# A decoder layer's gates kept as tanh of half the projection, with the one and the half folded into later instructions

**Profiler page.** One profiled execution on the slowest core, in us unless ns is written; L12 is line 12 of the kernel. 1 busy time (PEld: TensorE's weight loads), 2 busy tenths in 40 slices (PEclk: granted clock), 3 DMA queues, 4 the chain that ended last, 5 costly groups with the idle time before them and its releaser, 6 DMA issues.

```text
span 2822.1 us, 45367 instructions; the slowest of 8 cores (2800.6 to 2822.1 us)
## 1 busy us (share of the span) xinstructions
PE 2354.3 (83%) x13976; PEld 1169.4 (41%) x13976; DVE 1211.7 (43%) x2452; ACT 919.6 (33%) x2194; POOL 391.7 (14%) x815
## 2 busy tenths in 40 slices
PE   3999697898899989989889876777688689797996
PEld 1445343344444444444445432334243344344453
DVE  2334143454463464463454333433543543654442
ACT  1122121343343353453354367423031122123210
POOL 1010110110110111014344111211000000000100
PEclk9999899899999999999999998898789899898998
DMA  7989987544554434438668683477758633643432
GB/s 148 171 155 209 222 236 172 185 146 140 178 162 141 163 133 157 164 105 206 150 140 176 183 243 125 141 195 172 213 128 189 229 127 130 215 165 105 172 120 90
DMA packets 108821, 465.64 MB, mean 165 GB/s; under 512 B 21456, under 2 KB 34384, under 8 KB 73136
## 3 DMA queue, kind: packets, MB, share of 16 engines
q1 hardware_dynamic: 68192, 317.60, 33.0%
q0 software_dynamic: 40400, 145.15, 27.1%
HBM read 470.30 MB, written 102.31 MB: 203 GB/s over the span
## 4 chain that ended last, share of the span: by engine, by line
PE 55%; DMA 19%; issue 7%; ACT 7%; DVE 7%; SPq 3%; POOL 1%; DVEq 0%; ACTq 0%; POOLq 0%
PE ps L1311 22%; PE ps L1331 15%; DMA arena<-w_gu 5%; DMA wscr<-arena 4%; PE ps L1347 3%; ACT arena L1609 2%; PE ps L2472 2%; DMA o_kv<-arena 2%; DVE arena L1653 2%; PE ps L2429 2%; DMA arena<-wscr 2%; PE ps L1297 1%; DMA arena<-w_d 1%; PE ps L1445 1%; DVE arena L1770 1%
## 5 line engine op out<-in xcount | busy, mean ns | idle before, releaser
L1311 PE MATMUL ps<-arena 128*128 128x512 bf16 x4224 | 981.8, 390 | 85.1 <-DMA arena<-w_gu 51.2
L1311 PEld LDWEIGHTS ps<-arena 128*128 128x128 bf16 x4224 | 414.7, 100 | 578.9 <-issue 144.6
L1331 PE MATMUL ps<-arena 128*128 128x512 bf16 x2200 | 497.4, 386 | 13.5 <-DMA arena<-w_d 13.3
L1669 DVE SCALAR_TENSOR_TENSOR arena<-arena,ps 128x512 f32<-128x512 f32 x264 | 181.2, 686 | 495.0 <-ACT arena L1522 495.0
L1522 ACT ACTIVATE arena<-ps 128x512 f32<-128x512 f32 x264 | 158.2, 600 | 554.8 <-PE ps L1311 544.3
L1331 PEld LDWEIGHTS ps<-arena 128*128 128x128 bf16 x2200 | 215.4, 99 | 272.1 <-issue 32.9
L1653 DVE SCALAR_TENSOR_TENSOR arena<-arena 128x1024 bf16<-128x1024 f32 (+1 forms) x136 | 173.6, 1280 | 220.0 <-POOL arena L1854 219.7
L1609 ACT ACTIVATE arena<-ps,arena 128x256 bf16<-128x256 f32 x384 | 176.5, 474 | 218.7 <-DVE arena L1770 218.5
L1675 DVE TENSOR_TENSOR arena<-ps,arena 128x512 bf16<-128x512 f32 x264 | 182.2, 690 | 72.2 <-PE ps L1311 63.1
L1509 ACT ACTIVATE arena<-arena 128x1024 bf16<-128x1024 f32 x136 | 143.3, 1055 | 170.5 <-DVE arena L2666 57.1
L1852 POOL TENSOR_SCALAR arena<-arena 128x1 f32<-128x1 f32 x136 | 26.1, 192 | 1068.4 <-ACT arena L1509 1061.0
(11 more groups left out here) (216 smaller groups left out, 2331.3 us busy)
## 6 DMA issues: line engine op xcount, KB each, us to landing
arena<-wscr SPq DMA_DIRECT2D x171, 1024.0 KB, 5.8
wscr<-arena SPq DMA_DIRECT2D x42, 1024.0 KB, 11.8
arena<-w_gu POOLq DMA_DIRECT2D x33, 1024.0 KB, 14.3
arena<-hs SPq DMA_DIRECT2D x30, 512.0 KB, 13.5
arena<-wscr SPq DMA_DIRECT2D x18, 768.0 KB, 5.1
arena<-w_d POOLq DMA_DIRECT2D x12, 1024.0 KB, 12.7
arena<-xo SPq DMA_DIRECT2D x17, 512.0 KB, 13.1
hs<-arena POOLq DMA_DIRECT2D x17, 512.0 KB, 7.7
```

What stands on the lines that cost most here:

```text
L1311: ins = e.matmul(self.ps[f.i][:, 0:512], lhsT=wv[:, w, k, col], rhs=self.uT1[:, k, 0:512], start=(k == 0), stop=(k == 7))
L1331: ins = e.matmul(self.ps[f.i][:, :], lhsT=self.hT[:, s.f0 + k, x * 128:(x + 1) * 128], rhs=wv[:, k, :], start=(s.part == 0 and k == 0), st ...
L1669: e.scalar_tensor_tensor(out=t[:, 0:512], in0=t[:, 0:512], scalar=1.0, in1=self.ps[g.i][:, :], op0=ALU.add, op1=ALU.mult).then_inc(self.fr ...
```

**Timings so far.**

| what | value |
|---|---|
| time, median of 3 runs (lowest, highest) | 2821.05 us (2819.35, 2857.18) |
| span of the profiled execution, slowest core (all cores) | 2822.1 us (2800.6 to 2822.1) |
| TensorE matmul busy | 2354.3 us, 83% |
| VectorE busy | 1211.7 us, 43% |
| ScalarE busy | 919.6 us, 33% |
| GpSimd busy | 391.7 us, 14% |
| ACT_TABLE_LOAD on ScalarE | 45, 1283 ns each |
| gate passes of 128x512 (Sigmoid), 64 | 593 to 597 ns each |
| feed-forward Tanh of 128x512 | 600 ns each |

**Reference program.**

```python
z = rmsnorm(h, mix_norm) @ w_in          # [q_A k_A v_A q_B k_B v_B g_a g_b]
branch_a = o_a @ w_branch_a              # (tokens, 512) @ (512, 1024)
branch_b = o_b @ w_branch_b              # (tokens, 256) @ (256, 1024)
h = h + (sigmoid(g_a) * branch_a + sigmoid(g_b) * branch_b) @ w_out
```

**Modification.** The gate passes compute tanh(g / 2). Since sigmoid(g) = (1 + tanh(g / 2)) / 2, the product with the branch becomes (gate + 1) * branch, in one scalar_tensor_tensor, and the sum that enters the output projection is twice as large. The residual addition of that projection multiplies by 0.5 as it adds; that of cross attention stays. The plan, the buffers, the matmuls and the transfers are the same.

```diff
@@ -2541,10 +2541,10 @@
             e.wait_ge(self.s_sgs[s.n % 4], 16 * (s.n // 4))
         e.wait_ge(self.full[f.i], f.k)
         if s.w < 2:
-            e.activation(out=g[:, s.w * tb:s.w * tb + 512], in_=self.ps[f.i][:, :], func=AF.Sigmoid).then_inc(self.free[f.i], 1)
+            e.activation(out=g[:, s.w * tb:s.w * tb + 512], in_=self.ps[f.i][:, :], func=AF.Tanh, scale=0.5).then_inc(self.free[f.i], 1)
         else:
-            e.activation(out=g[:, 512:640], in_=self.ps[f.i][:, 0:128], func=AF.Sigmoid)
-            e.activation(out=g[:, tb + 512:tb + 640], in_=self.ps[f.i][:, 128:256], func=AF.Sigmoid).then_inc(self.free[f.i], 1)
+            e.activation(out=g[:, 512:640], in_=self.ps[f.i][:, 0:128], func=AF.Tanh, scale=0.5)
+            e.activation(out=g[:, tb + 512:tb + 640], in_=self.ps[f.i][:, 128:256], func=AF.Tanh, scale=0.5).then_inc(self.free[f.i], 1)
 
     def act_ga(self, e, s):
         b = s.b
@@ -2552,12 +2552,12 @@
         r = s.j
         for f, out in ((s.a, sa[r]), (s.g, sb[r])):
             e.wait_ge(self.full[f.i], f.k)
-            e.activation(out=out[:, 0:512], in_=self.ps[f.i][:, :], func=AF.Sigmoid).then_inc(self.free[f.i], 1)
+            e.activation(out=out[:, 0:512], in_=self.ps[f.i][:, :], func=AF.Tanh, scale=0.5).then_inc(self.free[f.i], 1)
         if s.tail:
             f = s.tail
             e.wait_ge(self.full[f.i], f.k)
-            e.activation(out=sa[r][:, 512:640], in_=self.ps[f.i][:, 0:128], func=AF.Sigmoid)
-            e.activation(out=sb[r][:, 512:640], in_=self.ps[f.i][:, 128:256], func=AF.Sigmoid).then_inc(self.free[f.i], 1)
+            e.activation(out=sa[r][:, 512:640], in_=self.ps[f.i][:, 0:128], func=AF.Tanh, scale=0.5)
+            e.activation(out=sb[r][:, 512:640], in_=self.ps[f.i][:, 128:256], func=AF.Tanh, scale=0.5).then_inc(self.free[f.i], 1)
 
     def act_mq(self, e, s):
         if s.b.c == 0 and s.j == 0:
@@ -2644,14 +2644,14 @@
             e.wait_ge(self.s_mm, s.mm - 1)
         n = 512
         e.wait_ge(self.full[s.a.i], s.a.k)
-        e.tensor_tensor(out=self.m[:, s.j, 0:n], in0=self.ps[s.a.i][:, :], in1=ga[:, 0:n], op=ALU.mult).then_inc(self.free[s.a.i], 1)
+        e.scalar_tensor_tensor(out=self.m[:, s.j, 0:n], in0=ga[:, 0:n], scalar=1.0, in1=self.ps[s.a.i][:, :], op0=ALU.add, op1=ALU.mult).then_inc(self.free[s.a.i], 1)
         e.wait_ge(self.full[s.g.i], s.g.k)
-        e.tensor_tensor(out=self.bt[:, 0:n], in0=self.ps[s.g.i][:, :], in1=gb[:, 0:n], op=ALU.mult).then_inc(self.free[s.g.i], 1)
+        e.scalar_tensor_tensor(out=self.bt[:, 0:n], in0=gb[:, 0:n], scalar=1.0, in1=self.ps[s.g.i][:, :], op0=ALU.add, op1=ALU.mult).then_inc(self.free[s.g.i], 1)
         if s.tail:
             n, f = 640, s.tail
             e.wait_ge(self.full[f.i], f.k)
-            e.tensor_tensor(out=self.m[:, s.j, 512:640], in0=self.ps[f.i][:, 0:128], in1=ga[:, 512:640], op=ALU.mult)
-            e.tensor_tensor(out=self.bt[:, 512:640], in0=self.ps[f.i][:, 128:256], in1=gb[:, 512:640], op=ALU.mult).then_inc(self.free[f.i], 1)
+            e.scalar_tensor_tensor(out=self.m[:, s.j, 512:640], in0=ga[:, 512:640], scalar=1.0, in1=self.ps[f.i][:, 0:128], op0=ALU.add, op1=ALU.mult)
+            e.scalar_tensor_tensor(out=self.bt[:, 512:640], in0=gb[:, 512:640], scalar=1.0, in1=self.ps[f.i][:, 128:256], op0=ALU.add, op1=ALU.mult).then_inc(self.free[f.i], 1)
         e.wait_ge(self.free[s.a.i], s.a.fr)
         e.wait_ge(self.free[s.last.i], s.last.fr)
         e.tensor_tensor(out=self.m[:, s.j, 0:n], in0=self.m[:, s.j, 0:n], in1=self.bt[:, 0:n], op=ALU.add).then_inc(self.s_mm, 1)
@@ -2663,7 +2663,10 @@
             if s.name == "out" and s.half == 0:
                 e.wait_ge(self.s_x[t.slot], 16 * t.nload)
             e.wait_ge(self.full[f.i], f.k)
-            e.tensor_tensor(out=x[:, c], in0=self.ps[f.i][:, :], in1=x[:, c], op=ALU.add).then_inc(self.free[f.i], 1)
+            if s.name == "out":
+                e.scalar_tensor_tensor(out=x[:, c], in0=self.ps[f.i][:, :], scalar=0.5, in1=x[:, c], op0=ALU.mult, op1=ALU.add).then_inc(self.free[f.i], 1)
+            else:
+                e.tensor_tensor(out=x[:, c], in0=self.ps[f.i][:, :], in1=x[:, c], op=ALU.add).then_inc(self.free[f.i], 1)
 
     def dve_mk(self, e, s):
         f = s.fill
```

**Predicted.** TensorE was taken as busiest overall, but from 1670 to 1800 us the chain of waits ran through ScalarE's table loads. Savings of 19 + 4 us, less 3 and 2, took 18 us off 2821: 2803 us, range 2790 to 2819.

**Effect.** The edit saved 0.73% of the run time.

| | before | after |
|---|---|---|
| time, median of 7 runs | 2827.69 us | 2805.17 us |
| ratio after / before, 95% interval | | 0.9927 (0.9905 to 0.995) |
| span of the profiled execution | 2822.1 us | 2800.7 us |
| ScalarE busy | 919.6 us | 863.1 us |
| ACT_TABLE_LOAD | 45 | 1 |

The ratio is 0.7% less time, about 21 us (0.0073 x 2821).

The account below looks back on a forecast made before the run.

Parts of the forecast that it names:

- One table for Tanh and Exp: ScalarE: Tanh and Exp share one table, as the feed-forward shows no load row, so nearly all loads go, 58 us in all.
- The price of one load: ScalarE, at each turn between Exp and Sigmoid passes: a table load costs 1283 ns, counted as 1.28 us on the chain.
- 15 loads on the chain between 1670 and 1800 us, 19 us, less 3 for a store: Gate projections between dilated attention units: 15 loads on the chain of waits give 19 us, less 3 for a scratch store.
- A store may hold back 3 us: At 1756.92 us the chain holds a 7.4 us store to scratch, which may hold back 3 us or so of the gain.
- 3 later loads, 4 us, and the transfer queue may keep 2 of them: From 1899 to 1907 us: 3 loads on the chain, 4 us; a gate store and transfer queue may keep 2 us.
- The sum: Whole kernel: 19 + 4, less 3 for the store and 2 for the queue, 18 us off 2821, or 2803 us.
- VectorE for nothing: Products and residual additions: the added one and the half ride in the instruction, 691 ns as before, at no cost.
- The way to the other side: Transfers after the gate stretch use up its earlier finish; the time stays at 2821 us or a little over, 2823 us.

**Why the prediction was right, and which steps of it missed.**

The change made the kernel faster by 0.7% (ratio 0.9927, 0.9905 to 0.995), 2805.2 us. **Main cause: the 44 table loads of 1283 ns with which ScalarE changed between Sigmoid and Exp are gone.** With the Tanh alone put in the kernel before, and VectorE as it was, the ratio was 0.9938 (0.9919 to 0.9958). With the Sigmoid back and the rest as changed it was 0.9996 (0.9983 to 1.0009). The forecast was 2803 us, in a range of 2790 to 2819.

- **One table for Tanh and Exp.** It was read from the feed-forward stage, where both alternate and no load row stands. That held: the profile after has one load in place of 45. "ScalarE: Activation LUTs", of the Trainium skill, lists tanh with exp in one set and sigmoid as the anchor of another in the section "Table sets: the hidden batching unit", and the trace agrees.
- **The price of one load.** The forecast took 1.28 us. In the trace before, a load starts at 1730.57 us and the Exp pass at 1731.87, 1.30 us later; between an Exp pass and the gate pass behind it a load adds 1.43 us (1.88 us with it, 0.45 us without). The Trainium skill, in "ScalarE: Activation LUTs", section "What ACT_TABLE_LOAD costs", gives 1283 ns for the load, as measured here, and a drain of about 1380 ns more for every switch, about 2.66 us in all. The trace shows no second part of that size at this switch, and the measurement decides. Two Copy passes that held ScalarE for 1.34 us together, put where the loads had been, took back about three quarters of the gain (ratio 0.9981, 0.9969 to 0.9992).
- **"15 loads on the chain between 1670 and 1800 us, 19 us, less 3 for a store": mis-sized.** From the first gate matmul of the later blocks to the first branch matmul the mean of 8 cores fell from 151.5 to 138.1 us, 13.4 us. The loads on the chain were counted as if nothing stood close behind them. Five successive rounds, each of two attention units, two gate steps and a norm, took 76.1 us with four loads in each and take 68.7 us without: 7.4 of 25.7 us. ScalarE now waits where it did not before, in one round 2.06 us for VectorE's row maximum and 1.54 us for TensorE, whose granted clock there is 0.77, as it was before (0.78). With half of the gate matmuls of that stretch left out it took 133.5 us, while the granted clock from 1665 to 1700 us was 0.75 in place of 0.82, so the gate matmuls are part of the new bound; how large a part was not separated.
- **"A store may hold back 3 us": more stores came in than were counted.** The forecast took one store of attention outputs (7.4 us on the chain) to hold back 3 us. After the change such stores hold more of the chain: in the mean of the 8 cores 22.2 us of that stretch beside 12.5 us before (24 stores beside 14). What they cost was not tested by a run. They don't set the stretch alone: the core with one of them on its chain took 138.1 us, the core with four 137.9 us.
- **"3 later loads, 4 us, and the transfer queue may keep 2 of them": mis-sized the other way.** From the first branch matmul to the last gate matmul it was 124.7 us and is 117.7, 7.0 us. The queue kept nothing of it: with the Sigmoid left in the gates of blocks 2 and 3 alone this stretch was 124.5 us, while the one before it kept its gain (139.3 us). From the cross attention's query matmul to the last gate matmul, where the loads stand, it is 3.7 us of the 7.0 (53.1 to 49.4 us), near the 4 us of the count. The other 3.3 us lie ahead of it, among waits for weights, where no load stands. That part took 69.7 to 72.0 us in the five kernels that have the loads, or passes in their place, in this stretch and 68.3 to 69.9 us in the three that have none, so part of it may be scatter; the cause stays open.
- **The sum.** 13.4 + 7.0 = 20.4 us, near the 0.7% of the ratio. The forecast's 16 + 2 = 18 us came out near by luck, as its two terms missed on opposite sides.
- **VectorE for nothing.** The forecast was that the added one and the half ride along. They do: product 688 ns (691 before), residual addition 692 ns (691 before).
- **The way to the other side**, that later transfers use the gain up, did not come about: from the last gate matmul to the last matmul of the feed-forward it was 849.9 us and is 847.8, within the scatter of the cores.

**What to carry to other kernels.**

Look for table loads as rows of their own and not only in ScalarE's busy share: here the engine was busy for 33% of the span, and yet 45 loads cost 0.7%, as they stood between engines that took turns. Writing sigmoid by tanh lets it share a table with exp, and the one and the half cost nothing where a product and an addition are made anyway. A count of them on the chain of waits is no forecast: 33 loads of 42 us gave 13.4 us in one stretch, and 4 loads of 5.1 us gave 7.0 us in the next. Ask how far behind the next engine and the next transfer stand.

**What the runs showed of the hardware that had not been expected.**

- Moving a load out of the time after a wait into the time before it gained nothing (ratio 1.0003, 0.9983 to 1.0024; 15.5 us a round beside 15.0, four small passes of 0.2 us included). The 4 us for which ScalarE idled ahead of the load were the answer to its own Square pass by way of GpSimd and VectorE, and the moved load delayed that pass.
- A load doesn't overlap the pass ahead of it: from an Exp pass's start to that of the gate pass behind it 1.88 us go by with a load of 1.28 us between them, and 0.45 us, as from 1727.0 to 1727.4 us after the change, without: 1.43 us for a load.
